# A two-block transformer layer stack: the gated scan with one operand buffer per level, and the last attention mixer in head pairs on quarters of a projection

## The edit

In the gated scan one buffer X per level holds keys times decay in the first half of each pair of runs and queries times decay in the second, and the product of a level is X with X; one subtraction makes both differences, ScalarE takes the sign in two exponentials, and a masked copy from PSUM into the sum takes the place of mask and addition. Keys and additions leave GpSimd. ScalarE makes the decay to the chunk's end and sums the squares; the heads' inverse norms are made in two batches, after head 6 is under way and at the end. In the last mixer a unit is two heads and one tile: each head has a score buffer, the near keys are one product and the context keys another, the turned probabilities go back into the same score buffer, and VectorE copies one head's, ScalarE the other's. 32 units stand every third quarter on one timetable, from quarter 25 on.

The diff, cut to its core (the lines taken out of the mixer stand in the kernel above):

```diff
-        qd = [loc(f"qd{i}", [P, S]) for i in range(3)]
-        kd = [loc(f"kd{i}", [P, S]) for i in range(3)]
+        eG = loc("eG", [P, S])
+        X = [loc(f"X{i}", [P, S]) for i in range(3)]
+        qx = loc("qx", [P, S])
+        kx = loc("kx", [P, S])
...
             def decay(h, n):
+                e4 = pairs(E[n % 2][:, :], LEVELS[n])
                 e.wait_ge(*s_dif.at(LAST * h + n + 1))
-                e.activation(E[n % 2][:, :], E[n % 2][:, :], ACT.Exp).then_inc(*s_exp.up())
+                e.activation(e4[:, :, 0, :], e4[:, :, 0, :], ACT.Exp, scale=-1.0)
+                e.activation(e4[:, :, 1, :], e4[:, :, 1, :], ACT.Exp).then_inc(*s_exp.up())
...
-                        e.wait_ge(*s_qd.at(LAST * h + LAST - 1))
-                        e.wait_ge(*s_kd.at(LAST * h + LAST - 1))
-                        e.activation(E[1][:, :], G[b][:, :], ACT.Exp).then_inc(*s_eG.up())
-                        e.wait_ge(*s_wd.at(h + 1))
-                        e.activation(w2[:, :], w2[:, :], ACT.Exp).then_inc(*s_w2.up())
+                        if h:
+                            e.wait_ge(*s_kx.at(h))
+                        e.activation(eG[:, :], G[b][:, :], ACT.Exp).then_inc(*s_eG.up())
+                        for c in range(NT):
+                            t = e.activation(w2[:, of(c)], G[b][:, of(c)], ACT.Exp, scale=-1.0, bias=G[b][:, (c + 1) * P - 1:(c + 1) * P])
+                        t.then_inc(*s_w2.up())
...
                         e.wait_ge(*s_oe.at(h + 1))
-                        e.activation(w2[:, :].rearrange("p (i d) -> p i d", d=HD), yv, ACT.Square).then_inc(*s_hsq.up())
+                        for i in range(NT):
+                            t = e.activation(scr[:, i, :], yv[:, i, :], ACT.Square, accum_out=h_ss[:, NT * h + i:NT * h + i + 1])
+                        t.then_inc(*s_hsq.up())
...
-                ref = g4[:, :, 0, L - 1:L].to_broadcast([P, S // (2 * L), L])
+                ref = g4[:, :, 0:1, L - 1:L].to_broadcast([P, S // (2 * L), 2, L])
...
-                    e.wait_ge(*s_kd.at(LAST * h))
-                e.tensor_tensor(e4[:, :, 0, :], ref, g4[:, :, 0, :], ALU.subtract)
-                e.tensor_tensor(e4[:, :, 1, :], g4[:, :, 1, :], ref, ALU.subtract).then_inc(*s_dif.up())
...
+            def operands(h, n):
+                L = LEVELS[n]
+                half = lambda ap, two: pairs(ap[:, :], L)[:, :, two, :]
                 e.wait_ge(*s_exp.at(LAST * h + n + 1))
                 if n >= 3:
                     e.wait_ge(*s_lvl.at(8 * h + n - 2))
-                elif n == 1 and h:
-                    e.wait_ge(*s_o.at(h))
                 if n == 0:
                     e.wait_ge(*s_evac.at(2 * h + 2))
-                e.tensor_tensor(qd[n % 3][:, :], qT[h % 2][:, :], E[n % 2][:, :], ALU.mult).then_inc(*s_qd.up())
+                e.tensor_tensor(half(X[n % 3], 0), half(kT[h % 2], 0), half(E[n % 2], 0), ALU.mult)
+                e.tensor_tensor(half(X[n % 3], 1), half(qT[h % 2], 1), half(E[n % 2], 1), ALU.mult).then_inc(*s_x.up())
...
             def masking(h, n):
                 e.wait_ge(*s_lvl.at(8 * h + n + 1))
                 mk = lmask[:, n, :].unsqueeze(1).to_broadcast([P, NT, P])
                 src = chunked(banks[2 + n % 3])
-                if n == 0 and h:
-                    e.wait_ge(*s_o.at(h))
-                if n >= 3:
-                    e.wait_ge(*s_add.at(LAST * h + n - 2))
-                dst = masked[n % 2] if n else attn
-                e.tensor_tensor(dst[:, :, :], src, mk, ALU.mult).then_inc(*s_msk.up())
+                if n == 0:
+                    if h:
+                        e.wait_ge(*s_o.at(h))
+                    e.tensor_tensor(attn[:, :, :], src, mk, ALU.mult).then_inc(*s_msk.up())
+                else:
+                    e.wait_ge(*s_msk.at(8 * h + n))
+                    e.copy_predicated(attn[:, :, :], mk.bitcast(I32), src).then_inc(*s_msk.up())
...
                         t.then_inc(*s_st.up())
-                    if h >= 0 and s == 11:
-                        e.wait_ge(*s_hsq.at(h + 1))
-                        step(e, e.tensor_reduce(h_ss(h), w2[:, :].rearrange("p (i d) -> p i d", d=HD), AX.X, ALU.add))
-                        inv_rms(e, h_ss(h), HD, h_tmp).then_inc(*s_inv.up())
+                    if h == AH - 1 and s == 4:
+                        head_norms(0)
...
+            for batch, (a, b) in enumerate(BATCHES):
+                e.wait_ge(*s_inv.at(batch + 1))
+                for h in range(a, b):
+                    yv = y[:, :, h * HD:(h + 1) * HD]
+                    e.tensor_tensor(yv, yv, h_ss[:, NT * h:NT * h + NT].unsqueeze(2).to_broadcast([P, NT, HD]), ALU.mult).then_inc(*s_pool.up())
+                    e.wait_ge(s_pool.sem, s_pool.n)
+                    e.tensor_tensor(yv, yv, og[:, :].unsqueeze(1).to_broadcast([P, NT, HD]), ALU.mult)
...
+        def scored_at(g):
+
+            return (g - 25) // 3 if g >= 25 and (g - 25) % 3 == 0 else None
+
+        def turned_at(g):
+
+            return (g - 27) // 3 if g >= 27 and (g - 27) % 3 == 0 and (g - 27) // 3 < UNITS else None
...
+        CLOCK = range(26 + 3 * UNITS)
...
+                n = turned_at(g)
+                if n is not None:
+                    e.wait_ge(*s_ex.at(2 * n + 2))
+                    for a, done in ((0, s_pt1), (1, s_pt2)):
+                        for c in range(len(blocks_of(n % NT))):
+                            t = e.transpose(score_ps[a][:, of(c)], probs[a][:, of(c)], ident[:, :])
+                        t.then_inc(*done.up())
...
+                    for a in range(2):
+                        e.matmul(score_ps[a][:, w0:512], qT[b][half(a), pair, of(i)], qT[b][half(a), 2, near[0] * P:(near[-1] + 1) * P], start=True, stop=False)
+                    for a in range(2):
+                        e.matmul(score_ps[a][:, 512:768], qT[b][half(a), pair, of(i)], qT[b][half(a), 2, S:S + CTX], start=True, stop=True)
+                    for a in range(2):
+                        for m in near:
+                            if m != i:
+                                c0 = w0 if m < i else 512 - P
+                                t = e.matmul(score_ps[a][:, c0:c0 + P], identb[:, :], band[:, 0 if m < i else 1, :], start=False,
+                                             stop=(m == near[-1] or near[-1] == i))
+                        t.then_inc(*s_sc.up())
+                if n is not None and n:
+                    n -= 1
+                    b, blocks = n // 8 % 2, blocks_of(n % NT)
+                    e.wait_ge(*s_pe1.at(n + 1))
+                    e.wait_ge(*s_pe2.at(n + 1))
+                    if n:
+                        e.wait_ge(*s_fin.at(n))
+                    for a in range(2):
+                        for c, m in enumerate(blocks):
+                            t = e.matmul(out_ps[:, half(a)], probsT[a][:, of(c)], vN[b][:, m, :], start=(c == 0), stop=(c == len(blocks) - 1))
+                    t.then_inc(*s_pv.up())
 
...
+                        e.wait_ge(*s_pv.at(n))
+                    e.activation(probsT[1][:, 0:w], score_ps[1][:, 0:w], ACT.Copy).then_inc(*s_pe2.up())
...
+                    pairs = lambda c: stats.rearrange("p (a c) -> p a c", c=4)[:, :, c:c + 1]
```

More of the change, by code:

```diff
@@ L1038, in gated @@
         vN = [loc(f"vN{i}", [P, NT, HD]) for i in range(2)]
-        masked = [loc(f"masked{i}", [P, NT, P]) for i in range(2)]
         w2 = loc("w2", [P, S])
         E = [loc(f"E{i}", [P, S]) for i in range(2)]
-        qd = [loc(f"qd{i}", [P, S]) for i in range(3)]
-        kd = [loc(f"kd{i}", [P, S]) for i in range(3)]
+        eG = loc("eG", [P, S])
+        X = [loc(f"X{i}", [P, S]) for i in range(3)]
+        qx = loc("qx", [P, S])
+        kx = loc("kx", [P, S])
+        scr = loc("scr", [P, NT, HD])
         lnb = loc("lnb", [P, S])
@@ L1175, in pe @@
                     if h >= 0 and s == 11:
-                        e.wait_ge(*s_add.at(LAST * (h + 1)))
+                        e.wait_ge(*s_msk.at(8 * h + 8))
+                        e.wait_ge(*s_qx.at(h + 1))
                         e.wait_ge(*s_st.at(h + 1))
@@ L1312, in dve @@
                     differences(h, 1)
-                    queries(h, 0)
+                    operands(h, 0)
                 for s in range(12):
@@ L1318, in dve @@
                         if s + 1 < LAST:
-                            queries(h, s + 1)
+                            operands(h, s + 1)
                         if s + 2 < LAST:
                             differences(h, s + 2)
-                        if s + 1 == LAST:
-                            g = chunked(G[b][:, :])
-                            e.tensor_tensor(chunked(w2[:, :]), g[:, :, P - 1:P].to_broadcast([P, NT, P]), g, ALU.subtract).then_inc(*s_wd.up())
                         if s:
@@ L1800, in mix_c, with tile_turned_at @@
         SC = HD2 ** -0.5
+        UNITS = 32
         of = lambda c: slice(c * P, (c + 1) * P)
-        WIDE = lambda t: 2 * (t // NT) + (0, 0, 1, 2)[t % NT]
```

(131 more changed lines are left out.)

202 lines of the change are left out of this document (21 added, 181 removed).

## What the kernel has to compute

```python
def gla_chunk_scan(q, k, v, log_f):
    """S_t = diag(f_t) S_{t-1} + k_t^T v_t ; o_t = q_t S_t. Inputs (B, S, H, d) f32."""
    ...
    def step(state, inp):
        qt, kt, vt, Gt = inp
        o_inter = jnp.einsum('bhtk,bhkv->bhtv', qt * jnp.exp(Gt), state)
        diff = Gt[:, :, :, None, :] - Gt[:, :, None, :, :]
        decay = jnp.where(causal, jnp.exp(jnp.where(causal, diff, 0.0)), 0.0)
        attn = jnp.einsum('bhtk,bhsk,bhtsk->bhts', qt, kt, decay)
        o_intra = jnp.einsum('bhts,bhsv->bhtv', attn, vt)
        g_last = Gt[:, :, -1:, :]
        k_dec = kt * jnp.exp(g_last - Gt)
        new_state = jnp.exp(g_last[:, :, 0, :])[..., None] * state + jnp.einsum('bhsk,bhsv->bhkv', k_dec, vt)
        return new_state, o_inter + o_intra
```

## Baseline

| what | value |
|---|---|
| median of 3 runs | 3754.36 us (3754.28 to 3758.02) |
| the profiled execution | 3749.46 us, span 3747.7 us |
| TensorE busy | 3258.5 us (87%) |
| VectorE busy | 1698.1 us (45%) |
| ScalarE busy | 1213.5 us (32%) |
| GpSimd busy | 340.9 us (9%) |
| granted TensorE clock, mean | 0.917 |
| memory traffic | 253.18 MB, mean 68 GB/s |

### Its profile

The page is one execution under the profiler, slowest core; times in us unless marked ns, Lnnn a source line. Parts: engine busy times, 40 slices in busy tenths (PEclk is TensorE's granted clock), DMA queues, the critical chain, the costliest instruction groups (busy, mean ns, idle before and its releaser), DMA issues. The chain is left out here.

```text
span 3747.7 us, 49383 instructions
## 1 busy us (share of the span) xinstructions
PE 3258.5 (87%) x19857; PEld 2900.2 (77%) x19880; DVE 1698.1 (45%) x3383; ACT 1213.5 (32%) x2368; POOL 340.9 (9%) x250
## 2 busy tenths in 40 slices
PE   6999997788877758979999779999996989989997
PEld 6888886788666658978788678888886877878786
DVE  5555554443666744445555333322334444333333
ACT  3333332362433325434544322121123323222222
POOL 0000000000344420000000020101110000011111
PEclk9999999898989979989999589999997888589999
DMA  4222221222455542221111012122121000013332
GB/s 138 68 60 60 68 68 34 80 67 75 131 149 160 145 118 82 77 64 34 39 36 54 3 29 65 55 72 62 57 76 28 17 18 9 1 43 99 92 95 74
DMA packets 400626, 253.18 MB, mean 68 GB/s; under 512 B 22288, under 2 KB 385936, under 8 KB 400400
## 3 DMA queue, kind: packets, MB, share of 16 engines
q1 hardware_dynamic: 399760, 246.36, 22.5%
q0 software_dynamic: 640, 3.67, 0.3%
HBM read 247.89 MB, written 2.10 MB: 67 GB/s over the span
## 5 line engine op out<-in xcount | busy, mean ns | idle before, releaser
L376 PE MATMUL proj<-slab_hi,hx_hi 128*128 128x384 f32 (+1 forms) x1664 | 590.7, 355 | 33.1 <-DVE o_lo L465 10.4
L341 DVE TENSOR_TENSOR slab_lo<-raw,slab_hi 128x1536 fp32r<-128x1536 f32 (+2 forms) x276 | 435.2, 1591 | 381.6 <-ACT slab_hi L334 381.0
L377 PE MATMUL proj<-slab_lo,hx_hi 128*128 128x384 f32 (+1 forms) x1664 | 561.0, 337 | 0.0
L378 PE MATMUL proj<-slab_hi,hx_lo 128*128 128x384 f32 (+1 forms) x1664 | 560.9, 337 | 0.0
L334 ACT ACTIVATE slab_hi<-raw 128x1536 fp32r<-128x1536 f32 (+2 forms) x276 | 348.6, 1289 | 404.3 <-PE scores L378 216.6
L376 PEld LDWEIGHTS proj<-slab_hi,hx_hi 128*128 128x128 f32 x1664 | 326.7, 196 | 37.2 <-DVE o_lo L465 10.9
L377 PEld LDWEIGHTS proj<-slab_lo,hx_hi 128*128 128x128 f32 x1664 | 326.5, 196 | 0.6
L378 PEld LDWEIGHTS proj<-slab_hi,hx_lo 128*128 128x128 f32 x1664 | 324.6, 195 | 0.0
L376 PE MATMUL proj<-hx_hi,slab_hi 128*128 128x512 f32 x480 | 200.6, 418 | 3.3 <-DVE hx_lo L436 1.8
L378 PE MATMUL proj<-hx_hi,slab_lo 128*128 128x512 f32 x480 | 192.0, 400 | 0.0
L377 PE MATMUL proj<-hx_lo,slab_hi 128*128 128x512 f32 x480 | 191.9, 400 | 0.0
(11 more groups left out here) (516 smaller groups left out, 7133.9 us busy)
## 6 DMA issues: line engine op xcount, KB each, us to landing
raw<-in_ada_w SPq DMA_DIRECT2D x96, 512.0 KB, 4.3
raw<-in_ffn_w SPq DMA_DIRECT2D x176, 256.0 KB, 3.4
raw<-in_w_in_a SPq DMA_DIRECT2D x146, 256.0 KB, 3.6
raw<-in_ffn_w SPq DMA_DIRECT2D x24, 768.0 KB, 5.8
raw<-in_w_in_b SPq DMA_DIRECT2D x50, 256.0 KB, 3.7
raw<-in_w_in_ab SPq DMA_DIRECT2D x48, 256.0 KB, 3.5
raw<-in_w_in_a SPq DMA_DIRECT2D x10, 768.0 KB, 5.0
raw<-in_w_in_b SPq DMA_DIRECT2D x10, 768.0 KB, 5.0
```

What stands on the lines that cost most here:

```text
L341: e.tensor_tensor(lo, src, hi.bitcast(F32), ALU.subtract).then_inc(*s_lo.up())
L376: e.matmul(dst, lh, rh, start=first, stop=False)
L377: e.matmul(dst, lh, rl, start=False, stop=False)
L378: return e.matmul(dst, ll, rh, start=False, stop=last)
```

## Measured

The kernel now needs 5.2% less time.

The changed kernel takes 3560.14 us (median of 4 runs, 3549.96 to 3569.76) against 3754.32 us before (3753.99 to 3758.02). The ratio is 0.9479, 95% interval 0.9454 to 0.9505: 194 us less. The profiled execution took 3564.86 us, span 3563.1 us, 184.6 us less than the span before. TensorE is busy 3134.4 us (88%, before 3258.5 us), GpSimd 176.3 us (before 340.9), the mean granted clock is 0.936 (before 0.917).

The account below looks back on a forecast made before the run. The prediction took the chain of difference, exponential, operands and mask to bound the gated scan, and TensorE the last mixer. 3754 - 65 - 100 = 3589 us; it expected 3590 us, between 3540 and 3660.

Parts of the forecast that it names:

- 65 us in the gated scan: Gated scan: most of the 53.2 us of waits for VectorE's level queries and some idle time called issue are saved.
- 100 in the last mixer: Last mixer: net saving, from 83 us on score products and some clock, against an open chain of maxima and exponentials.
- The price of a score product: Last mixer: wide score products cost about a third per column, leaving some 45 of 128 us, 83 us saved.
- some clock: Last mixer: a less dense TensorE should get back some clock; no size given.
- The open softmax chain: Last mixer: maxima and exponentials lie open in the last eight or nine units; at worst 4 us more in all 32.
- What paced the gated scan: Gated scan: difference, exponential, operands and mask set the pace; 53.2 of TensorE's 81.1 us idle was for VectorE's level queries.
- GpSimd's place in the chain: Gated scan: the change drops GpSimd's key products, 1.58 us each, from the pacing chain, and its additions with them.
- my rival: Both stretches: mixer stalls turn 100 us into a loss of 28, a dropping clock eats the scan's 65; 3782 us, slower 0.04.

## Afterwards

### Why the prediction was right, and where its reasons were not

**The total.** The forecast was 3590 us, 3540 to 3660, from 65 us in the gated scan and 100 in the last mixer. It came to 3560 us, with 77.3 and 109.7 us in the two stages of the profile. Both terms were some 10 us too small.

**The main cause** is that the two heads' score products in the last mixer, each on 64 of TensorE's rows, now run side by side. Before, pieces of 128 columns of one head came one after another on the same row half, and none of the 576 records started together with the one before it; in the changed kernel 125 of 256 do, where 128 would be every pair. With just the old products put back into the changed kernel, in its new timetable, the mixer took 440.9 us (before the change 438.3, after 328.6) and the kernel 3675.5 us instead of 3560. That is all of the mixer's gain: some 72 us of it in the scores and bands, some 32 in the unchanged weighing products at the lower clock. With pieces still narrow but the two heads alternating it took 343.9 us. The other 77.3 us, in the gated scan, have their causes below.

**The price of a score product.** I read it as a matter of width, 0.30 us for 512 columns against 0.22 for 128, a third of the price per column, 83 us saved. (Both prices are of a record and not of a piece, which leaves two; the ratio is the same.) The sum of scores and bands fell by 104 us (155.8 to 51.8). The price was near, the reason was not. Narrow pieces took 123.9 us in turn and 65.4 when the heads alternated; making them wide on top of that brought 13.6 us more. At full clock a further narrow record on one row half costs 0.11 us, and so do two records that start together on the two halves. The row from which I took the wide price, the 512-column pieces of the differential stage, has the halves side by side as well: its 320 score records start as 160 pairs. So the price carried over by luck, because the new products happened to be paired like those. The Trainium skill, in "TensorE: Matmul & The Clock Gate", Part 3 on packing small matmuls, says that small matmuls on separate tiles of the array run concurrently; the pairs that start 0.01 us apart agree. The Trainium skill says there too that a weight load overlaps matmuls under way only when the row group differs. That is not what limits these products: on one half the records, each with its own load, follow each other at the same 0.11 us as the pairs. Wide products of one head at a time were not run. The attempt at it, with the heads in turn in the program, took 3560.03 us, but TensorE ran 122 of its 256 records beside another all the same.

**The clock in the mixer** was in the forecast without a number ("some clock"). It is a good part: the 576 products that weigh the values, the same before and after, took 93.9 us before, 81.6 after, and 113.2 with the old score products in the new timetable, at mean clocks of 0.78, 0.87 and 0.70. Before, the last 103 us ran at 0.50, 1.2 GHz, with TensorE busy 98% and nothing idle ahead of it that would explain it. What sets the clock there stays open. Roughly, the busier TensorE was over the mixer, the lower its clock (busy 93% at 0.70, 89% at 0.78, 85% at 0.87, 84% at 0.92), but a low clock also keeps it busy longer, so these rows do not say which comes first.

**The open softmax chain.** I feared that the units of two heads would stall, at worst by 4 us more each. They do wait, but 28.6 us in all ahead of the scores of 32 units, and in the last 56 us TensorE is busy only 47.3. The new timetable showed no gain by itself: 440.9 against 438.3 us with the old products, at the lower clock of 0.70 against 0.78. What it does at the same clock is not shown, nor whether wide products would have done as well in the old timetable, whose units of one head leave nothing to run side by side.

**What paced the gated scan.** I took the 53.2 us of waits for VectorE's level queries as the pace of the levels, set by difference, exponential, operands and mask. That reading failed. They were seven gaps, one at each head's end, where VectorE made the head's inverse norm before it began the next head's differences. With that norm work put back at each head's end (the sums of squares stayed on ScalarE) the stage took 368.4 us instead of 321.3. The levels had a wait of their own, GpSimd's full-width keys, and the profile listed it as issue: the product started 0.10 us after the key operation ended. With the old levels and the norm moved away the stage was 368.2 us. So each half of the change is worth 30 us of the 77.3 by itself, and 17 us come only with both.

**GpSimd beside VectorE.** I gave GpSimd's place in the chain as the reason. Being in the chain is not the fault as such: with the key half of each operand back on GpSimd, 256 columns, VectorE's differences grew from 683 to 1000 ns and the kernel still took 3554 us. The old levels differ from that run in the full width of the keys, the two operands and the additions; which of these used up the slack was not taken apart.

**The clock in the gated scan** went the other way than my rival feared, which was a clock that drops as the gaps close. It rose from 0.89 to 0.96, worth 12 us of TensorE's busy time for the same 2919 records, and I had put nothing down for it. The idle time before the level products fell by 69.6 us (81.1 to 11.5), close to the 65 that I had counted on, so these 12 us are the size of the miss. Neither half of the change gave them alone: TensorE's busy time was 303.0 and 306.3 us with one half, 303.4 before, 291.6 with both, which is 14 of the 17 us of interplay. Behind a gap of 6.19 us TensorE ran at half clock for 5.7 us; behind one of 1.36 us it did not, and behind waits of just under 2 us it did in five of seven cases. The Trainium skill says in "TensorE: Matmul & The Clock Gate", on oscillation in real kernels, of a kernel that waits for data between its bursts that every burst starts at the low clock; the seven gaps of 6.19 us and more, with a granted clock of 0.50 to 0.62 over the 5 us behind each, agree.

### What to carry to other kernels

Where heads of 64 rows are multiplied on TensorE, look whether the records of the two row halves start together before counting columns. Put products of both halves next to each other with nothing on all 128 rows between them; here that took the narrow pieces from 123.9 to 65.4 us, and fewer, wider products from there to some 51. Check in the trace that an order written in the program is the order that ran, before an experiment is read as a comparison of two orders. Before moving work between engines, find where in the period a wait stands: a short chain of small operations at the seam of two heads (2.4 us of VectorE, and a gap of 6.19 us where 1.36 us stood without it) cost TensorE more than its own length, because the clock fell behind the gap. A wait called issue may be an engine that the profile cannot name; compare the start with the ends of the other engines' instructions.

### What the runs showed of the hardware that was not expected

- Two fp32 records of 128 columns on the two row halves start within 0.01 us of each other and take the 0.11 us that one takes. With the band products between them that is 0.08 us a record alternating and 0.16 in turn at full clock.
- The halves pair up without the program asking for it (whether TensorE or the compiler does this is not shown): with near and context keys of head 0 ahead of head 1 in the program, head 1's near product started 0.01 us behind head 0's (2841.39 and 2841.40) and 0.7 us ahead of head 0's context product (2842.11). With a band product on all 128 rows between them, narrow pieces in turn were paired in 80 of 576 records.
- TensorE ran at 1.2 GHz for the last 103 us of the mixer while 98% busy. In the changed kernel the last 56 us had a clock of 0.70 and the whole mixer 0.87. The same mixer code took 328.6 us in one profiled run and 314.7 to 315.3 us in three others, at clocks of 0.87 and 0.92 to 0.93; the changed kernel's four times spread over 20 us.
- VectorE's difference of 512 columns takes 683 ns on average with GpSimd all but idle and 1000 ns with GpSimd's key halves beside it.
